# Order of the last tile's router work and place of the slots' weights in a two-layer trunk kernel

## The chip, the cores and the metric

The kernel runs on one core of a Trainium2 chip. The metric is the device time of one execution in microseconds (us); the time before is 1504.18 us, the median of 3 runs (1501.71, 1504.18 and 1509.85). The engines of a core run side by side and meet only at semaphores: PE (TensorE, matmuls and transposes; its weight loads are listed as PEld), DVE (VectorE), ACT (ScalarE), POOL (GpSimd, which here issues the indirect DMAs) and SP (SyncE, which here issues the weight DMAs).

## The reference, cut to what matters

```python
def trunk_layer(x, mods, n1, n2, mix_p, kf, attend, moe_p):
    sh1, sc1, g1, sh2, sc2, g2 = mods
    h = rmsnorm(x, n1) * (1 + sc1) + sh1
    y, k, v = token_mixers(h, *mix_p, kf, attend)
    x = x + g1 * y
    h = rmsnorm(x, n2) * (1 + sc2) + sh2
    x = x + g2 * hier_moe(h, *moe_p)
    return x, k, v

def hier_moe(h, rc_w, rc_b, rf_w, rf_b, e_gate, e_up, e_down):
    lc = (t @ rc_w + rc_b).astype(jnp.float32)        # 4 groups
    grp = lax.top_k(lc, 1)[1][:, 0]
    lf = (t @ rf_w + rf_b).reshape(N, N_GROUPS, EXPERTS_PER_GROUP)
    top_l, top_i = lax.top_k(lf[rows, grp], TOP_K)    # 2 of 8 experts
    gw = jax.nn.softmax(top_l, axis=-1) * pg[:, None]
    ...
    return (jax.nn.silu(xb @ e_gate[e]) * (xb @ e_up[e])) @ e_down[e]   # per block of slots
```

There are 2 layers, 640 tokens (512 latent, 128 context) of 1024 numbers, and 32 experts with a hidden width of 256. All is float32.

## The kernel before, in words

The program is written out by hand: every engine has its own list of instructions in the order in which the code stands, and semaphores connect them. No scheduler moves anything. An engine that waits for a semaphore holds up all that stands behind the wait on it.

The change touches one stretch, which occurs once in each layer. The 640 tokens are five tiles of 128, numbered 0 to 4. For each tile the output projection (PE, L1348) gives the new x. ACT and DVE normalise it, PE transposes it (`columns_of_x`, L1048), and ACT and DVE write the modulated columns into hT (ACT L1530, DVE L1857). Then:

- `router(t)`, PE L1313: 16 matmul instructions give 36 logits for each token of the tile.
- `rows_of_h(t)`, PE L1336: hT is transposed back into rows. ACT copies them into `htok` (L1743) and starts a DMA that stores them in DRAM as h_scratch (ACTq L1746). Call this the store of tile t.
- `choose_group(t)` (DVE L2153 to L2161) and `choose_experts(t)` (DVE L2167 to L2178) pick the group and the two experts of each token.
- `ranks(t)`, PE L1321 and L1322: matmuls that count a token's rank within its expert. They wait for `choose_experts(t)`.
- `place(t)`, DVE L2185 to L2190, and `entries(t)`, PE L1328: one-hots and a matmul that write which token sits in which slot of an expert.
- After tile 4, DVE writes the slot table `tabs` (L2229). POOL waits for this table and for all stores of h_scratch (`hs_st`), and then gathers 64 slots of expert 0 and of expert 1 by indirect DMA (L884).
- DVE makes the one-hots of all slots and the weighted one-hots (L2241, L2242), PE multiplies them (L1383, L1386), and DVE copies the result, the weight of every slot, into `wsl` (L2244).

Then come 28 static expert blocks and a loop for what overflows. In block n, PE transposes the gathered rows (`rows_in`, L1393) and ACT copies them (L1773). PE does gate and up (`gate_up`, L1402), ACT the SiLU (L1780), DVE the product (L2321). PE transposes it (`hidden_in`, L1409), DVE copies (L2323), PE does the down projection (`down`, L1417), and DVE scales the result by `geff` (L2329), which `slot_gates` (L2313, L2314) has made from wsl. POOL scatters it (L889) and issues further gathers. Within block n, PE does `rows_in` of block n + 1 between `gate_up` and `hidden_in`. SP issues a 1 MB gate and a 1 MB up weight load after each `gate_up`, and a 1 MB down weight load after each `down`.

Of the kernel before, what the change touches and what calls it, by code (L numbers as in the profile page):

```python
# [101 lines left out]
def trunk(nc, io, out):  # L102
    ctx = ExitStack()
    with ctx:
# [153 lines left out]
        kept_slot = at(work, 6144, 2 * NT, P)  # L258
# [295 lines left out]
        def norm_event(l, n, t):  # L554
            return 10 * l + 5 * n + t
# [388 lines left out]
        def _(pe):  # L944
# [132 lines left out]
            for l in range(DEPTH):  # L1077
# [292 lines left out]
                pe.wait_ge(h_act, norm_event(l, 1, NT))  # L1370
                pe.wait_ge(h_dve, norm_event(l, 1, NT))
                pe.wait_ge(hs_ev, nth(l, hs_ev, 2 * (NT - 1)))
                rows_of_h(NT - 1)
                router(NT - 1)
# [5 lines left out]
                pe.wait_ge(ro_w, l + 1)  # L1380
                for q in range(2):
                    for t in range(NT - 1):
                        mm(ps[:, 4, 0:NE], kept_slot[:, q * NT + t, :], ohw[:, q * NT + t, :],  # L1383
                           start=(q + t == 0), stop=(q * NT + t == 2 * NT - 2))
                for q in range(2):
                    last = mm(ps[:, 4, NE:2 * NE], kept_slot[:, q * NT + NT - 1, :], ohw[:, q * NT + NT - 1, :],  # L1386
                              start=(q == 0), stop=(q == 1))
                last.then_inc(ro_wm, 1)
# [34 lines left out]
                for n in range(NSTAT):  # L1423
# [33 lines left out]
                    if n + 1 < NSTAT:  # L1457
                        pe.wait_ge(xg_in[1 - s], nth(l, xg_in[1 - s], 16 * ((n + 1) // SLOTS + 1)))
                        rows_in(1 - s).then_inc(xt_mm, 1)
                    else:  # L1460
# [366 lines left out]
        def _(dve):  # L1827
# [13 lines left out]
            def row(ap, n):  # L1841

                return ap.rearrange("p (b a) -> p b a", b=1).to_broadcast([P, n, ap.shape[1]])
# [138 lines left out]
            for l in range(DEPTH):  # L1982
# [231 lines left out]
                root(l, 1, NT - 1).then_inc(st_dg, 1)  # L2214
                choose_experts(NT - 2)
                modulate(l, 1, NT - 1, 1)
# [23 lines left out]
                w10 = wgt_[:, :, :].rearrange("p q t -> p (q t)")  # L2240
                V.tensor_tensor(kept_slot[:, :, :], row(iota, 2 * NT), bc(sr, P), ALU.is_equal)  # L2241
                V.tensor_tensor(ohw[:, :, :], ohe, bc(w10, NE), ALU.mult).then_inc(ro_w, 1)  # L2242
                dve.wait_ge(ro_wm, nth(l, ro_wm, 2))
                step(V.tensor_copy(wsl[:, :, 0:NE], ps[:, 4, 0:2 * NE].rearrange("p (g n) -> p g n", g=2)))  # L2244
                dve.wait_ge(gate_in, nth(l, gate_in, 48))
# [71 lines left out]
                for n in range(NSTAT):  # L2317
                    s = n % SLOTS
                    slot_gates(s, wsl[:, :, n])
# [3 lines left out]
                    V.tensor_copy(he[:, s, :, :].rearrange("p k t -> p (k t)"), ps[:, 2, 0:2 * BR]).then_inc(he_ok, 1)  # L2323
                    if n + 1 == NSTAT and l > 0:
                        dve.wait_ge(over_clear, l)
# [111 lines left out]
```

## Time and profile before

| | |
|---|---|
| median of 3 runs | 1504.18 us |
| the profiled execution | 1504.9 us |
| its span, first to last instruction | 1503.1 us |
| PE busy | 1267.5 us (84%) |
| DVE busy | 695.3 us (46%) |
| ACT busy | 330.4 us (22%) |
| POOL busy | 261.8 us (17%) |
| mean granted TensorE clock | 0.928 of full speed |

The profiled execution is 0.7 us above the median and 1.8 us longer than its own span. The stretch in question lies at about 450 to 488 us in the first layer and at about 1180 to 1219 us in the second. A layer's 28 static blocks take some 250 us in the first layer and some 230 us in the second.

### The profile page before, as it was taken

How to read it: one execution, taken by the hardware profiler on the slowest of the kernel's cores; microseconds unless marked ns; L12 is line 12 of the kernel's file. 1: busy time of each engine (PE TensorE's matmuls, PEld its weight loads, DVE VectorE, ACT ScalarE, POOL GpSimd, SP SyncE). 2: the span in 40 equal slices, each digit the busy share in tenths (PEclk: the TensorE clock that was granted, in tenths of full speed). 3: DMA queues.
4: the chain of work that ended last, by engine and by line, in shares of the span. 5: the costliest groups of instructions: out<-in, count | busy, mean ns of one | idle time of the engine just before them, and what ended most of it. 6: DMA issues, size and time to landing. Idle time of an engine off the chain costs nothing.

```text
span 1503.1 us, 17386 instructions
## 1 busy us (share of the span) xinstructions
PE 1267.5 (84%) x6662; PEld 739.4 (49%) x6662; DVE 695.3 (46%) x1544; ACT 330.4 (22%) x663; POOL 261.8 (17%) x265
## 2 busy tenths in 40 slices
PE   3899998988997888999883999898799788888880
PEld 1456474455555445555441466544555554454440
DVE  3327456365353554553334077454725524343335
ACT  4411124310332111111114011442013311111112
POOL 4210110001001233232230017100000022322220
PEclk9999999999995999999996899999999789999895
DMA  9747330064017999999988430204420679999975
GB/s 351 278 175 259 140 109 28 29 208 147 15 58 246 385 370 409 382 412 392 402 340 338 194 112 21 88 28 123 172 112 28 257 292 418 418 417 418 415 307 219
DMA packets 74101, 357.49 MB, mean 238 GB/s; under 512 B 13261, under 2 KB 22091, under 8 KB 38824
## 3 DMA queue, kind: packets, MB, share of 16 engines
q1 hardware_dynamic: 58588, 323.34, 55.5%
q0 software_dynamic: 12704, 22.03, 4.0%
q10 hardware_dynamic: 2732, 11.08, 1.9%
q8 instruction: 50, 0.82, 0.2%
q14 instruction: 27, 0.22, 0.0%
HBM read 339.31 MB, written 31.23 MB: 247 GB/s over the span
## 4 chain that ended last, share of the span: by engine, by line
PE 64%; DMA 14%; DVE 12%; issue 4%; ACT 3%; POOL 1%; SPq 1%; ACTq 0%; POOLq 0%; DVEq 0%
PE ps L1348 9%; PE ps L1402 9%; PE ps L1417 8%; DMA work<-h_scratch,tabs 5%; PE ps L1188 5%; PE ps L1093 4%; DMA ring<-in_ada_w 3%; PE ps L1149 3%; PE ps L957 2%; PE ps L1120 2%; PE ps L1281 2%; DMA work<-h_scratch,icol 2%; PE ps L1409 2%; DMA work<-y_scratch 2%; PE ps L1010 1%
## 5 line engine op out<-in xcount | busy, mean ns | idle before, releaser
L1402 PE MATMUL ps<-ring,work 128*64 128x256 f32 x1312 | 156.9, 394 | 2.9 <-ACT work L1773 1.5
L1417 PE MATMUL ps<-ring,work 128*64 128x512 f32 x456 | 127.9, 687 | 28.5 <-DVE work L2323 18.8
L1348 PE MATMUL ps<-ring,yT 128*128 128x512 f32 x320 | 141.0, 595 | 1.0 <-DVE yT L2138 1.0
L1402 PEld LDWEIGHTS ps<-ring,work 128*64 128x64 f32 x1312 | 101.5, 144 | 74.4 <-issue 31.9
L889 POOL DMA_INDIRECT y_scratch<-work,tabs x56 | 66.2, 1183 | 313.5 <-DVE work L2329 313.5
L884 POOL DMA_INDIRECT work<-h_scratch,tabs x60 | 64.9, 1082 | 288.9 <-DVE tabs L2229 258.9
L2329 DVE TENSOR_TENSOR work<-ps,yT 128x512 f32<-128x512 f32 x56 | 38.7, 692 | 137.9 <-PE ps L1417 137.9
L2015 DVE SCALAR_TENSOR_TENSOR work<-work,prmT 128x655 f32<-128x655 f32 x120 | 97.8, 898 | 0.0
L1348 PEld LDWEIGHTS ps<-ring,yT 128*128 128x128 f32 x320 | 59.5, 190 | 70.3 <-issue 68.4
L1188 PE MATMUL ps<-hT,ring 128*128 128x512 f32 x192 | 90.9, 617 | 1.1 <-DVE ring L2032 1.1
L1780 ACT ACTIVATE work<-ps 64x256 f32<-64x256 f32 x56 | 21.1, 376 | 295.2 <-PE ps L1402 295.1
L1402 PE MATMUL ps<-inv_s,work 128*64 128x256 f32 x320 | 72.9, 381 | 0.5 <-DMA mix_s<-in_exp_up 0.5
L1402 PE MATMUL ps<-mix_s,work 128*64 128x256 f32 x320 | 73.0, 381 | 0.0
L1093 PE MATMUL ps<-hT,ring 128*128 128x512 f32 x128 | 68.5, 617 | 1.7 <-POOL hT L855 1.7
L1417 PEld LDWEIGHTS ps<-ring,work 128*64 128x64 f32 x456 | 31.2, 149 | 74.9 <-issue 43.8
L957 PE MATMUL ps<-ring,c_act 128*32 128x512 f32 x320 | 47.3, 676 | 16.7 <-DMA ring<-in_ada_w 16.6
L1773 ACT ACTIVATE work<-ps 128x512 f32<-128x512 f32 x70 | 41.8, 597 | 86.0 <-PE ps L1393 86.0
L863 POOL TENSOR_TENSOR yT<-yT 128x512 f32<-128x512 f32 x4 | 31.7, 7929 | 163.3 <-ACT yT L1644 163.3
L1402 PEld LDWEIGHTS ps<-inv_s,work 128*64 128x64 f32 x320 | 44.1, 138 | 32.6 <-issue 13.3
L2321 DVE TENSOR_TENSOR work<-work,ps 64x256 f32<-64x256 f32 x56 | 23.8, 425 | 76.7 <-ACT work L1780 76.0
L1188 PEld LDWEIGHTS ps<-hT,ring 128*128 128x128 f32 x192 | 35.4, 194 | 45.3 <-issue 43.5
L1393 PE MATMUL ps<-sq,work 128*128 128x128 f32 x280 | 46.1, 288 | 12.4 <-DMA work<-h_scratch,tabs 7.9
(395 smaller groups left out, 2099.4 us busy)
## 6 DMA issues: line engine op xcount, KB each, us to landing
ring<-in_exp_down SPq DMA_DIRECT2D x57, 1024.0 KB, 11.5
ring<-in_exp_gate SPq DMA_DIRECT2D x41, 1024.0 KB, 9.7
ring<-in_exp_up SPq DMA_DIRECT2D x41, 1024.0 KB, 12.7
ring<-in_ada_w SPq DMA_DIRECT2D x40, 1024.0 KB, 7.9
inv_s<-in_exp_gate SPq DMA_DIRECT2D x20, 1024.0 KB, 9.6
mix_s<-in_exp_up SPq DMA_DIRECT2D x20, 1024.0 KB, 12.7
ring<-in_w_in SPq DMA_DIRECT2D x16, 1024.0 KB, 8.3
fwd_s<-in_exp_down SPq DMA_DIRECT2D x11, 1024.0 KB, 16.9
```

The source lines that it names most:

```text
L884: pool.indirect_dma_start(xg[:, s, :], None, H_half, bass.IndirectOffsetOnAxis(ap=rows.bitcast(U32), axis=0), bounds_check=2 * T - 1, oob_ ...
L889: pool.indirect_dma_start(Y_half, bass.IndirectOffsetOnAxis(ap=rows.bitcast(U32), axis=0), ye[:, s, :], None, bounds_check=2 * T * TOPK - ...
L957: last = mm(ps[32 * g:32 * g + 32, 5, :], c_act[:, k, :], w[:, 512 * g:512 * g + 512], start=(k == 0), stop=(k == KC - 1))
L1093: mm(ps[:, m, :], lhs, hT[:, k, 0:LS], start=(k == 0), stop=(k == KC - 1))
L1149: mm(ps[:, bank, :], lhs, hT[:, k, 0:LS], start=(k == 0), stop=(k == KC - 1))
L1188: last = mm(ps[:, 7, :], wh[m // 2][:, k, m % 2 * P:(m % 2 + 1) * P], hT[:, k, 0:LS], start=(k == 0), stop=(k == KC - 1))
L1348: last = mm(ps[:, (4, 6)[n % 2], :], yT[:, k, t * P:(t + 1) * P], wo[k // 2][:, k % 2, h * HALF:(h + 1) * HALF], start=(k == 0), stop=(k = ...
L1393: last = tr(ps[:, 0, k * P:(k + 1) * P], xg[:, s, k * P:(k + 1) * P], ident)
L1402: last = mm(ps[BR * q:BR * q + BR, 1, 0:FE], xe[:, s, kb, BR * h:BR * h + BR], w[q][:, k, :], start=(k == 0), stop=(k == KC - 1))
L1417: last = mm(ps[BR * h:BR * h + BR, 3, :], he[:, s, k, :], wd[:, k, HALF * h:HALF * h + HALF], start=(k == 0), stop=(k == 1))
L1773: return A(xe[:, s, :, :], ps[:, 0, :].rearrange("p (k t) -> p k t", k=4), ACT.Copy)
L2015: V.scalar_tensor_tensor(out=acc[:, c, :], in0=glu[:, c, j:j + CONV], scalar=prmT[:, c, j:j + 1], in1=acc[:, c, :], op0=ALU.mult, op1=ALU. ...
```

## The change

Three edits, each in both layers:

1. On PE, `router(4)` stands ahead of `rows_of_h(4)`; before, it stood behind. On DVE, the modulation of tile 4 stands ahead of `choose_experts(3)`; before, behind.
2. The matmuls of the slots' weights (L1383, L1386) leave their place ahead of `rows_in(0)`. They are now done in block 0, behind `rows_in(1)` and ahead of `hidden_in(0)`. The copy into wsl and the `slot_gates` of block 0 follow there on DVE.
3. The one-hots L2241 and L2242 wait for the first gather to land (`xg_in[0]`), and `kept_slot` lies at another place in `work`, over `htok`, which all stores have left by then.

```diff
-        kept_slot = at(work, 6144, 2 * NT, P)
+        kept_slot = at(work, 4736, 2 * NT, P)
@@ PE
                 ranks(NT - 2)
-                pe.wait_ge(h_act, norm_event(l, 1, NT))
-                pe.wait_ge(h_dve, norm_event(l, 1, NT))
+                router(NT - 1)
                 pe.wait_ge(hs_ev, nth(l, hs_ev, 2 * (NT - 1)))
                 rows_of_h(NT - 1)
-                router(NT - 1)
                 entries(NT - 2)
                 ranks(NT - 1)
                 entries(NT - 1)
...
-                pe.wait_ge(ro_w, l + 1)
-                for q in range(2):
-                    for t in range(NT - 1):
-                        mm(ps[:, 4, 0:NE], kept_slot[:, q * NT + t, :], ohw[:, q * NT + t, :],
...
+                def slot_weights():
+
+                    pe.wait_ge(ro_w, l + 1)
...
                         rows_in(1 - s).then_inc(xt_mm, 1)
+                        if n == 0:
+                            slot_weights()
@@ DVE
                 choose_group(NT - 2)
                 root(l, 1, NT - 1).then_inc(st_dg, 1)
+                modulate(l, 1, NT - 1, 1)
                 choose_experts(NT - 2)
-                modulate(l, 1, NT - 1, 1)
                 place(NT - 2)
...
+                dve.wait_ge(xg_in[0], nth(l, xg_in[0], 16))
                 V.tensor_tensor(kept_slot[:, :, :], row(iota, 2 * NT), bc(sr, P), ALU.is_equal)
                 V.tensor_tensor(ohw[:, :, :], ohe, bc(w10, NE), ALU.mult).then_inc(ro_w, 1)
-                dve.wait_ge(ro_wm, nth(l, ro_wm, 2))
-                step(V.tensor_copy(wsl[:, :, 0:NE], ps[:, 4, 0:2 * NE].rearrange("p (g n) -> p g n", g=2)))
-                dve.wait_ge(gate_in, nth(l, gate_in, 48))
...
-                    slot_gates(s, wsl[:, :, n])
+                    if n:
+                        slot_gates(s, wsl[:, :, n])
...
+                    if n == 0:
+                        dve.wait_ge(ro_wm, nth(l, ro_wm, 2))
+                        step(V.tensor_copy(wsl[:, :, 0:NE], ps[:, 4, 0:2 * NE].rearrange("p (g n) -> p g n", g=2)))
+                        dve.wait_ge(gate_in, nth(l, gate_in, 48))
+                        slot_gates(s, wsl[:, :, n])
```

PE, from the choice of tile 3 to block 0 (the first rows, L1321 and L1322, are `ranks(3)`; L1313 is `router(4)`, L1336 `rows_of_h(4)`, L1383 and L1386 the slots' weights, L1393 `rows_in`, L1402 `gate_up`, L1409 `hidden_in`):

```order
 L1321 MATMUL ps<-route,sq 128x32
 L1322 MATMUL ps<-route,sq 128x32
+L1313 MATMUL ps<-wr,hT 128x36 x8
 L1336 MATMUL ps<-sq,hT 128x128 x8
-L1313 MATMUL ps<-wr,hT 128x36 x8
 L1328 MATMUL ps<-work 128x64 x2
```

The router's matmuls pass the eight transposes, but `ranks(3)` still stands ahead of both.

Also PE, from the last count over all tiles (L1379 before, L1377 after) to block 0:

```order
-L1379 MATMUL ps<-route,sq 128x32
+L1377 MATMUL ps<-route,sq 128x32
+L1393 MATMUL ps<-sq,work 128x128 x4
+L1402 MATMUL ps<-ring,work 64x256 x16
+L1393 MATMUL ps<-sq,work 128x128 x4
 L1383 MATMUL ps<-yT,work 128x32 x8
 L1386 MATMUL ps<-yT,work 128x32 x2
-L1393 MATMUL ps<-sq,work 128x128 x4
-L1402 MATMUL ps<-ring,work 64x256 x16
-L1393 MATMUL ps<-sq,work 128x128 x4
 L1409 MATMUL ps<-sq,work 128x64 x2
 L1417 MATMUL ps<-ring,work 64x512 x4
```

The ten matmuls of the slots' weights (two instructions each in the trace) leave the place ahead of block 0's transposes for the place ahead of its `hidden_in`.

DVE before, around the modulation of tile 4 (L1857), from the root of its norm (L1849) to `place(3)` (L2185):

```order
L1849 RECIPROCAL stat<-stat 128x1
L2167 TENSOR_REDUCE route<-route 128x1
L2168 SCALAR_TENSOR_TENSOR route<-route,iota 128x32
L2170 TENSOR_REDUCE route<-route 128x1
L2171 TENSOR_SCALAR route<-iota,route 128x32
L2173 SCALAR_TENSOR_TENSOR route<-route 128x32
...
L2175 TENSOR_TENSOR route<-route 128x32
L2178 TENSOR_TENSOR route<-route 128x32
L1857 TENSOR_SCALAR hT<-ps,gain,mods 128x128 x4
L2185 TENSOR_TENSOR work<-route,iota 128x128
```

DVE after, the same place (line numbers are 2 higher there):

```order
L1851 RECIPROCAL stat<-stat 128x1
L1859 TENSOR_SCALAR hT<-ps,gain,mods 128x128 x4
L2169 TENSOR_REDUCE route<-route 128x1
L2170 SCALAR_TENSOR_TENSOR route<-route,iota 128x32
L2172 TENSOR_REDUCE route<-route 128x1
L2173 TENSOR_SCALAR route<-iota,route 128x32
L2175 SCALAR_TENSOR_TENSOR route<-route 128x32
...
L2177 TENSOR_TENSOR route<-route 128x32
L2180 TENSOR_TENSOR route<-route 128x32
L2187 TENSOR_TENSOR work<-route,iota 128x128
```

The four modulation instructions pass the eleven of `choose_experts(3)`, the last of which releases `ranks(3)`.

## Rows read from the trace of the kernel before

**Rows 1.** Timeline, layer 0, before the table (start us, duration us, engine line operation)

```profile
449.83 0.17 DVE L2167 TENSOR_REDUCE route<-route 128x1 f32<-128x32 f32 x1
...
452.28 0.19 DVE L2178 TENSOR_TENSOR route<-route 128x32 f32<-128x32 f32 x1
...
453.22 1.37 DVE L1857 TENSOR_SCALAR hT<-ps,gain,mods 128x128 f32<-128x128 f32 x4 [0.75 <-PE ps L1048]
453.26 0.61 PE L1322 MATMUL ps<-route,sq 128*128 128x32 f32 x2
...
455.82 1.94 PE L1336 MATMUL ps<-sq,hT 128*128 128x128 f32 x8 [1.94 <-ACT work L1743]
...
457.34 3.54 PEld L1313 LDWEIGHTS ps<-wr,hT 128*128 128x128 f32 x16
...
458.89 0.33 ACTq L1746 DMA_DIRECT2D h_scratch<-work  x1
```

**Rows 2.** Timeline, layer 0, from the table to the first rows

```profile
468.45 0.28 DVE L2229 SCALAR_TENSOR_TENSOR tabs<-ps,iota,yT 128x64 int32<-128x64 f32 x1
...
469.47 1.49 DVE L2241 TENSOR_TENSOR work<-iota,route 128x1280 f32<-128x1280 f32 x1
469.69 2.26 POOL L884 DMA_INDIRECT work<-h_scratch,tabs  x1 [6.58 <-DVE tabs L2229]
...
472.26 1.02 POOL L884 DMA_INDIRECT work<-h_scratch,tabs  x1 [0.31 <-issue]
...
475.50 0.90 PEld L1393 LDWEIGHTS ps<-sq,work 128*128 128x128 f32 x4
```

**Rows 3.** Chain of waits, layer 0: router of tile 3, weights of the slots

```profile
446.63 1.72 PE ps L1313 x16
...
471.42 3.62 PE ps L1383 x16
475.04 0.85 PE ps L1386 x4
```

**Rows 4.** Timeline, layer 1, the same places

```profile
1183.74 1.36 DVE L1857 TENSOR_SCALAR hT<-ps,gain,mods 128x128 f32<-128x128 f32 x4
...
1188.22 3.54 PEld L1313 LDWEIGHTS ps<-wr,hT 128*128 128x128 f32 x16
...
1200.47 2.30 POOL L884 DMA_INDIRECT work<-h_scratch,tabs  x1 [252.33 <-DVE tabs L2229]
...
1207.36 0.72 PEld L1393 LDWEIGHTS ps<-sq,work 128*128 128x128 f32 x4 [0.74 <-DMA work<-h_scratch,tabs]
```

**Rows 5.** Stores L1746: the last two of layer 0 (455:460), then 399:452

```profile
DMA to landing us min/median/max: 8.2/8.8/9.5
```

```profile
DMA to landing us min/median/max: 2.6/2.6/2.6
```

**Rows 6.** Gathers L884: 469:471, 472:479, 1203:1204

```profile
DMA to landing us min/median/max: 3.9/3.9/3.9
```

```profile
DMA to landing us min/median/max: 3.2/3.3/3.4
```

```profile
DMA to landing us min/median/max: 4.6/4.6/4.6
```

**Rows 7.** By stretch: busy per engine, PEclk, DMA share, GB/s (last three)

```profile
469.00:470.00 1.00, 0.00 (x0) 0.00 (x0) 0.90 (x4) 0.00 (x0) 0.31 (x1) 0.50 1.09 203
471.00:472.00 1.00, 0.58 (x3) 0.58 (x3) 0.36 (x1) 0.00 (x0) 0.95 (x1) 0.50 0.06 12
480.00:484.00 4.00, 3.95 (x26) 2.08 (x23) 0.11 (x1) 0.39 (x2) 0.00 (x0) 0.76 0.06 24
1199.00:1204.00 5.00, 2.10 (x11) 1.97 (x11) 3.01 (x8) 0.00 (x0) 3.23 (x2) 0.50 1.02 385
1240.00:1432.00 192.00, 166.74 (x1124) 92.32 (x1120) 74.89 (x185) 23.33 (x48) 54.45 (x48) 0.94 1.01 417
```

**Rows 8.** Timeline, layer 0, block 0

```profile
484.37 0.45 PE L1409 MATMUL ps<-sq,work 64*128 64x64 f32 x2 [0.42 <-DVE work L2321]
```

More of the change, by code:

```diff
@@ L1379, in _ @@
                 mm(ps[:, 4, 96:96 + NE], ones, before[:, NT, :], start=True, stop=True).then_inc(ro_wm, 1)
-                pe.wait_ge(ro_w, l + 1)
-                for q in range(2):
-                    for t in range(NT - 1):
-                        mm(ps[:, 4, 0:NE], kept_slot[:, q * NT + t, :], ohw[:, q * NT + t, :],
[L1384 to L1388, printed above, removed]
+                def slot_weights():
+                    pe.wait_ge(ro_w, l + 1)
+                    for q in range(2):
+                        for t in range(NT - 1):
+                            mm(ps[:, 4, 0:NE], kept_slot[:, q * NT + t, :], ohw[:, q * NT + t, :],
+                               start=(q + t == 0), stop=(q * NT + t == 2 * NT - 2))
+                    for q in range(2):
+                        last = mm(ps[:, 4, NE:2 * NE], kept_slot[:, q * NT + NT - 1, :], ohw[:, q * NT + NT - 1, :],
+                                  start=(q == 0), stop=(q == 1))
+                    last.then_inc(ro_wm, 1)
                 def rows_in(s):
```

## The prediction

> **What bounds the kernel now.** I read the chain of waits through the two stretches that the change touches, then the timeline of each, then DMA landings and the DMA's load by stretch. The reader is to see three limits in turn.
>
> From the choice of tile 3 to the slot table, work passes serially between PE, ACT and DVE. In layer 0, `choose_experts(3)` runs from 449.83 to 452.47, the modulation of tile 4 from 453.22 to 454.59, the transposes of `rows_of_h(4)` from 455.82, and the router's weight loads from 457.34 [rows 1]. The table starts at 468.45 and the first gather at 469.69 [rows 2].
>
> From the table to the first rows, two branches run beside each other: the gather, and the slots' weights on DVE and PE. In layer 0 the gather lands 3.9 us after its start [rows 6], at 473.6, but PE is with the slots' weights until 475.04 + 0.85 = 475.9 [rows 3]; the first rows' load overlaps their end and starts at 475.50, with no wait [rows 2]. In layer 1 the first rows wait 0.74 us for the gather, until 1207.36 [rows 4]. So the weights end last in layer 0 and the gather in layer 1.
>
> Behind that, the blocks run with the DMA engines full: over 192 us of layer 1 they move 417 GB/s at a share of 1.01 [rows 7].
>
> **Part 1, the router ahead of its transposes.** The router needs only the modulation, which ends at 454.59, so it could start 2.7 us earlier than it does. But the order shows `ranks(3)` still ahead of it, and `ranks(3)` waits for `choose_experts(3)`, which DVE now does behind the modulation. DVE used to do it while it would have waited for PE's columns anyway; now that time is idle. In layer 0: modulation ends 454.59; the choice takes 452.47 - 449.83 = 2.64, so it ends at about 457.25; a twentieth for the hand-over; `ranks(3)` takes 0.9 to 1.0 (between the choice's end at 452.47 and 453.87 lie a part of the columns and both groups [rows 1]; two pairs of instructions at the same low clock, 0.43 + 0.55 by their weight loads). The router starts at about 458.3 instead of 457.34: +1.0 us. In layer 1: 1183.74 + 1.36 = 1185.10, + 2.64 + 0.05 + 0.98 = 1188.8 instead of 1188.22 [rows 4]: +0.6. What follows the router up to the table (choice of tile 4, ranks, place, entries) is the same, and the transposes and `entries(3)` fit on PE while DVE chooses for tile 4. So the table comes 1.0 and 0.6 us later.
>
> Every instruction issued by the moved step counts. The store of tile 4 follows the transposes, which now start after the router's 3.54 us of loads, at 461.9, instead of 455.82. Before, the store's DMA was issued at 458.89, 3.07 after the transposes' start [rows 1]; now at about 464.95, and in layer 1 at 1188.8 + 3.54 + 3.07 = 1195.4. POOL's gather waits for that store. How long it takes to land depends on load: 2.6 us in a quiet stretch, 8.2 and 9.5 us beside the expert weights [rows 5].
>
> Layer 0: bounds 464.95 + 2.6 = 467.6 (no limit, since the table is ready at 469.7) and 464.95 + 9.5 = 474.5. The engines are still full at 469 to 470 but empty from 471 [rows 7], and no new weights are issued in between, so I take the end of this traffic, 471.0. Layer 1: full from 1199 through 1204 [rows 7], so I take 8.2 us: 1203.6; bounds 1198.0 (no limit) and 1204.9.
>
> **Part 2, the slots' weights out of the way.** L2241 and L2242 no longer run beside the first gather's issue. The first gathers take POOL 2.26 and 2.30 us, beside L2241 (1.49 us); the next one 1.02 [rows 2, 4]. I credit the gather with the landing of those in quiet stretches, 3.2 to 3.4 us, instead of 3.9 [rows 6]. The Trainium skill, GPSIMD Engine Reference, section Key points, says that POOL shares its SBUF interfaces with VectorE and contends with VectorE instructions that have two SBUF inputs. L2241 is one, and the trace agrees by those two durations, though a first issue could also be slow by itself. By the rule the issue takes 1.0 and the landing 3.3; if the slow issue stayed, the landing would too (3.9), and the sum would be about 1 us higher.
>
> The gather starts 0.96 us after the end of what it waits for (468.73 to 469.69 [rows 2]).
> - Layer 0: 471.0 + 0.96 + 3.3 = 475.2 against 475.50: -0.3. Bounds: without the store's limit 468.73 + 1.0 + 0.96 + 3.2 = 473.9, -1.6; with the late store 474.5 + 0.96 + 3.9 = 479.3, +3.8.
> - Layer 1: 1203.6 + 0.9 + 3.5 = 1208.0 against 1207.36: +0.6. Bounds: without the store 1200.47 + 0.6 + 4.6 [rows 6] = 1205.7, -1.7; with a late one 1204.9 + 0.9 + 4.6 = 1210.4, +3.0.
>
> **Part 3, the slots' weights in block 0.** These are 20 instructions. Before, they took 3.62 + 0.85 = 4.47 us at the low level of PE's clock [rows 3] (granted 0.50, 1.2 GHz). In block 0 they come behind `rows_in(1)`, at 484.37 - 0.42 = 483.95 [rows 8], where the clock has risen again: the stretch 480 to 484 has 0.76 on average [rows 7]. At the high level (2.4 GHz) 16 like instructions, router(3), take 1.72 us [rows 3], so 20 take 2.15. PE was idle there for 0.42 us until `hidden_in(0)` at 484.37 [rows 8], while ACT and DVE made the product. That gap hides 0.42; the rest, +1.7 us, is on the path: `hidden_in`, its copy, `down` and the `gate_up` of block 1 stand behind on PE. The new work on DVE (copy to wsl, two gates, about 1.5 us) lies beside `down(0)`, eight instructions of 128x512, so it costs nothing; without that cover it would delay the product of block 0 by under 1 us. The one-hots wait for the gather, last 2 us and are beside `rows_in(0)` and `gate_up(0)`, which fill PE up to 483 [rows 7, 8]: nothing. POOL's second gather no longer shares with them either, and has time until the end of `gate_up(0)`. SP in layer 1 issues the weights of block 3 after both `rows_of_h` and router, 2 us later than before; they are needed some 30 us later: nothing.
>
> Does a delay in block 0 reach the end? A late `down(0)` also sends the scatter and SP's next down weights later. Where the loop is limited by the DMA stream, a hole in the stream is lost too. I pass it on whole: +1.7 in each layer. Bounds: 0 (the stream has slack) and 4.47 - 0.42 = 4.05 (all at the low clock).
>
> **Sum.** Layer 0: -0.3 + 1.7 = +1.4. Layer 1: +0.6 + 1.7 = +2.3. Together +3.7 us. The profiled execution took 1504.9, which makes 1508.6; it lay 0.7 above the median of the runs, so I predict 1507.9. A change of under 0.5%, 7.5 us, can't be told from none here.
>
> **Rivals.**
> - *The store is no limit.* It lands before the table, since it has less traffic ahead than at 456. Then the gather comes 1.6 and 1.7 us earlier than before, which cancels the block's 1.7 each: 3.4 - 3.3 = +0.1, 1504.3. For it: weights issued at 450 have mostly landed by 465. Against it: the DMA share of 1.0 at 469 to 470 and until 1204 [rows 7].
> - *The DMA stream hides block 0.* The loop's end is set by bytes at 417 GB/s [rows 7] and the 1.7 us go into slack: -0.3 + 0.6 = +0.3, 1504.5, and with the first rival -3.3, 1500.9. Against it: the stream starts only with the end of `gate_up(0)`, and from 471 on the engines are nearly idle, so block 0 is where the stream has no backlog to live on.
> - *The clock stays low (slower).* Before, PE had the slots' weights from 471.4 to 475.9, right ahead of block 0; now it is idle there, some 6 us, until the gather lands. If the rise that came within 480 to 484 comes only after block 0's `hidden_in`, the 20 instructions cost 4.47 instead of 2.15 (+2.3), and the last 1.4 us of `gate_up(0)` that ran at the high level double (+1.4). That is 3.7 us per layer: 3.7 + 7.4 = +11.1, 1515.3. It decides if the rise comes later than 2 us after its old place. For it: the granted clock is 0.50 in all stretches of rows 7 up to `gate_up(0)`, so nothing is left of the high level to keep. Against it: it was 0.50 at 471 to 472 too, with the narrow weight matmuls running, and they had not raised it when they ended; it rose only in `gate_up(0)`. The Trainium skill, TensorE: Matmul & The Clock Gate, Part 1, says that activity releases the throttle; by it, idling instead of 4.5 us of work could move the rise.
> - *The router starts early after all.* This needs `ranks(3)` not to wait for the choice. Then the store leaves at 461.3 and 1191.8, the gather lands about 1.2 and 1 us earlier than before, and the total is +1.2, 1505.4. The order speaks against it.
>
> **How the numbers follow.** The sum as forecast 0.55 (its own range 1505 to 1511); store no limit 0.18; stream hides block 0, 0.14; clock low 0.08; router early 0.02; other 0.03. The range goes from 1501.5 (both gains together nearly reached) to 1513 (one layer with the low clock or the late store), and leaves out the case of both layers. Faster by over 0.5% needs more than both gains: 0.03. Slower by over 0.5% is the clock case and the tail of late stores: 0.10. Within: 0.87.
>
> **What would show it.** Router's loads in layer 0 about 4.9 us behind the start of the modulation or more, behind L1322. Store of tile 4 issued about 6 us later, and landing behind the table. First gather 1.0 to 1.1 us on POOL. `rows_in(0)` waits for the gather in both layers. L1383 and L1386 together about 2.2 us. `hidden_in(0)` 8.9 us behind `rows_in(0)`'s start in layer 0 becomes 10.6. I am wrong if the store lands long before the table, if the 20 instructions take over 3 us, or if the layers' blocks take as long as before from `hidden_in(0)` on plus or minus more than 3 us.

## The result, and the profile after

| | before | after |
|---|---|---|
| median of 20 runs | 1505.8 us | 1510.82 us |
| lowest to highest | 1501.2 to 1512.18 | 1499.35 to 1518.37 |
| span of the profiled execution | 1503.1 us | 1506.8 us |
| mean granted TensorE clock | 0.928 | 0.934 |

The ratio after to before is 1.0031, with a 95% interval of 1.0016 to 1.0045. That is +4.7 us (+2.4 to +6.8), where +3.7 was forecast. It is inside the 0.5% that was called no change, but its interval does not reach zero: the loss is small and real. The time itself is 1510.82 us where 1507.9 was forecast. Of these 2.9 us, 1.6 come from the starting point: the kernel before has a median of 1505.8 us over 20 runs and had 1504.18 over the 3 that the forecast started from.

Both executions have to be compared from a common point, since they differ by some microseconds before the changed stretch. I take the start of tile 4's columns (L1048) as zero, and the start of block 1's SiLU (L1780 before, L1782 after), where its `gate_up` has ended, as the end. Timeline of the kernel before, layer 0 and then layer 1 (start us, duration us, engine line operation; idle time ahead of it and what ended it in brackets):

```profile
451.24 1.09 PE L1048 MATMUL ps<-sq,work 128*128 128x128 f32 x4 [1.61 <-ACT work L1515]
490.64 0.38 ACT L1780 ACTIVATE work<-ps 64x256 f32<-64x256 f32 x1 [6.06 <-PE ps L1402]
...
1182.59 1.06 PE L1048 MATMUL ps<-sq,work 128*128 128x128 f32 x8 [1.61 <-ACT work L1515]
1221.71 0.38 ACT L1780 ACTIVATE work<-ps 64x256 f32<-64x256 f32 x1 [6.05 <-PE ps L1402]
```

That is 39.4 us in layer 0 and 39.1 in layer 1. The timeline of the kernel after, layer 0 (its lines are 2 higher on ACT and on DVE up to the gather; L1377 was L1379):

```profile
447.79 1.07 PE L1048 MATMUL ps<-sq,work 128*128 128x128 f32 x8 [1.61 <-ACT work L1517]
448.90 1.37 DVE L1859 TENSOR_SCALAR hT<-ps,gain,mods 128x128 f32<-128x128 f32 x4 [2.43 <-PE ps L1048]
452.89 0.63 PE L1321 MATMUL ps<-route,sq 128*128 128x32 f32 x2 [4.03 <-DVE route L2180]
453.69 3.53 PEld L1313 LDWEIGHTS ps<-wr,hT 128*128 128x128 f32 x16
460.25 0.33 ACTq L1748 DMA_DIRECT2D h_scratch<-work  x1
464.81 0.28 DVE L2231 SCALAR_TENSOR_TENSOR tabs<-ps,iota,yT 128x64 int32<-128x64 f32 x1
468.36 1.12 POOL L884 DMA_INDIRECT work<-h_scratch,tabs  x1 [8.90 <-DMA h_scratch<-work]
471.13 0.71 PEld L1393 LDWEIGHTS ps<-sq,work 128*128 128x128 f32 x4 [6.37 <-DMA work<-h_scratch,tabs]
473.01 6.01 PE L1402 MATMUL ps<-ring,work 128*64 128x256 f32 x32 [0.77 <-ACT work L1775]
479.44 1.87 PE L1383 MATMUL ps<-yT,work 128*128 128x32 f32 x16
481.15 0.61 PE L1386 MATMUL ps<-yT,work 128*128 128x32 f32 x4
481.69 0.45 PE L1409 MATMUL ps<-sq,work 64*128 64x64 f32 x2
487.96 0.38 ACT L1782 ACTIVATE work<-ps 64x256 f32<-64x256 f32 x1 [7.72 <-PE ps L1402]
```

Layer 1:

```profile
1190.73 3.53 PEld L1313 LDWEIGHTS ps<-wr,hT 128*128 128x128 f32 x16
1197.29 0.33 ACTq L1748 DMA_DIRECT2D h_scratch<-work  x1
1201.81 0.28 DVE L2231 SCALAR_TENSOR_TENSOR tabs<-ps,iota,yT 128x64 int32<-128x64 f32 x1
1207.56 1.07 POOL L884 DMA_INDIRECT work<-h_scratch,tabs  x1 [256.89 <-DMA h_scratch<-work]
1211.01 0.71 PEld L1393 LDWEIGHTS ps<-sq,work 128*128 128x128 f32 x4 [9.25 <-DMA work<-h_scratch,tabs]
1212.89 6.41 PE L1402 MATMUL ps<-ring,work 128*64 128x256 f32 x32 [0.77 <-ACT work L1775]
1228.25 0.38 ACT L1782 ACTIVATE work<-ps 64x256 f32<-64x256 f32 x1 [7.72 <-PE ps L1402]
```

The reader is to see four things. First, PE is idle for 4 us ahead of `ranks(3)`, which ends when DVE has done the choice of tile 3 (L2180), and the router starts behind it. Second, what ends POOL's idle time at the first gather is no longer the table (`tabs` [rows 2, 4]) but the store of h_scratch: 3.3 us behind the table's end in layer 0, 5.5 in layer 1, where 0.9 to 1.0 was the hand-over before. Third, the gather is issued in 1.12 and 1.07 us instead of 2.26 and 2.30 [rows 2, 4]. Fourth, block 0 now holds the 20 matmul instructions, and its `gate_up` takes 6.01 and 6.41 us.

The landing of the last store (L1748), in layer 0 and then in layer 1:

```profile
DMA to landing us min/median/max: 7.2/7.2/7.2
```

```profile
DMA to landing us min/median/max: 9.5/9.5/9.5
```

The distances from the columns' start, in us, where the columns themselves take 1.94 or 1.07 according to the clock (so a layer can shift by 0.9 for that alone):

| | before, layer 0 / 1 | after, layer 0 / 1 |
|---|---|---|
| router's loads start | 6.1 / 5.6 | 5.9 / 5.9 |
| last store issued | 7.7 / 7.2 | 12.5 / 12.5 |
| table written (start) | 17.2 / 16.7 | 17.0 / 17.0 |
| first gather starts on POOL | 18.5 / 17.9 | 20.6 / 22.7 |
| first rows' loads on PE | 24.3 / 24.8 | 23.3 / 26.2 |
| SiLU of block 1 | 39.4 / 39.1 | 40.2 / 43.4 |

The last line gives +0.8 and +4.3, in all +5.1, which is the measured +4.7 within its interval. It is made up like this (us, after less before):

| part of the stretch | layer 0 | layer 1 |
|---|---|---|
| columns to first rows' loads | -0.9 | +1.4 |
| first rows' loads to start of `gate_up(0)` | -0.2 | 0.0 |
| `gate_up(0)`, to start of `rows_in(1)` | +0.2 | +1.2 |
| `rows_in(1)` to start of `hidden_in(0)`, where the 20 instructions now stand | +1.7 | +1.7 |
| `hidden_in(0)` to SiLU of block 1 | 0.0 | 0.0 |

Outside the two stretches the profiled executions take 1424.6 us before and 1423.2 after. That fits a loss that is made inside them, but one trace of each kernel can't prove it: over the twelve traces used here this rest lies between 1418.9 and 1433.3 us.

### The profile page after: what moved, and what is told of

It reads as the page before. It is cut to its first block, busy times and chain, and to the rows that moved or that the text cites. A ratio compares the mean times of both kernels' runs of the same rounds, so it can differ in the third digit from the quotient of the medians.

```text
span 1506.8 us, 17386 instructions
## 1 busy us (share of the span) xinstructions
PE 1259.1 (84%) x6662; PEld 733.9 (49%) x6662; DVE 695.4 (46%) x1544; ACT 330.1 (22%) x663; POOL 259.0 (17%) x265
## 4 chain that ended last, share of the span: by engine, by line
PE 65%; DMA 14%; DVE 11%; issue 4%; ACT 3%; POOL 1%; SPq 1%; ACTq 0%; POOLq 0%; DVEq 0%
PE ps L1402 10%; PE ps L1348 9%; PE ps L1417 8%; PE ps L1188 5%; DMA work<-h_scratch,tabs 5%; PE ps L1093 4%; DMA ring<-in_ada_w 4%; PE ps L1149 3%; PE ps L957 2%; PE ps L1120 2%; PE ps L1281 2%; PE ps L1409 2%; DMA work<-y_scratch 1%; PE ps L1010 1%; PE ps L1195 1%
## 5 line engine op out<-in xcount | busy, mean ns | idle before, releaser
L1402 PE MATMUL ps<-ring,work 128*64 128x256 f32 x1312 | 160.5, 400 | 3.2 <-DMA ring<-in_exp_up 1.7
L1417 PE MATMUL ps<-ring,work 128*64 128x512 f32 x456 | 127.7, 686 | 30.7 <-DVE work L2324 19.8
L1402 PEld LDWEIGHTS ps<-ring,work 128*64 128x64 f32 x1312 | 103.5, 147 | 78.1 <-issue 37.9
L884 POOL DMA_INDIRECT work<-h_scratch,tabs x60 | 62.4, 1040 | 291.5 <-DMA h_scratch<-work 265.8
L1782 ACT ACTIVATE work<-ps 64x256 f32<-64x256 f32 x56 | 21.0, 375 | 304.7 <-PE ps L1402 304.6
L1402 PE MATMUL ps<-inv_s,work 128*64 128x256 f32 x320 | 72.3, 379 | 1.3 <-DMA mix_s<-in_exp_up 1.3
L1402 PE MATMUL ps<-mix_s,work 128*64 128x256 f32 x320 | 72.4, 379 | 0.0
L1393 PE MATMUL ps<-sq,work 128*128 128x128 f32 x280 | 45.9, 287 | 26.4 <-DMA work<-h_scratch,tabs 21.3
L957 PE MATMUL ps<-ring,c_act 128*32 128x512 f32 x320 | 47.4, 677 | 17.2 <-DMA ring<-in_ada_w 17.1
L1402 PEld LDWEIGHTS ps<-inv_s,work 128*64 128x64 f32 x320 | 43.7, 137 | 31.9 <-issue 12.9
## 6 DMA issues: line engine op xcount, KB each, us to landing
fwd_s<-in_exp_down SPq DMA_DIRECT2D x11, 1024.0 KB, 16.7
```

The source lines that it names most:

```text
L884: pool.indirect_dma_start(xg[:, s, :], None, H_half, bass.IndirectOffsetOnAxis(ap=rows.bitcast(U32), axis=0), bounds_check=2 * T - 1, oob_ ...
L957: last = mm(ps[32 * g:32 * g + 32, 5, :], c_act[:, k, :], w[:, 512 * g:512 * g + 512], start=(k == 0), stop=(k == KC - 1))
L1393: last = tr(ps[:, 0, k * P:(k + 1) * P], xg[:, s, k * P:(k + 1) * P], ident)
L1402: last = mm(ps[BR * q:BR * q + BR, 1, 0:FE], xe[:, s, kb, BR * h:BR * h + BR], w[q][:, k, :], start=(k == 0), stop=(k == KC - 1))
L1417: last = mm(ps[BR * h:BR * h + BR, 3, :], he[:, s, k, :], wd[:, k, HALF * h:HALF * h + HALF], start=(k == 0), stop=(k == 1))
```

## The experiments

For each run the sum of the two distances to block 1's SiLU, less that of before (78.5), is called the local difference. It comes from one profiled execution of each kernel, and two things move it that no edit touches: the columns (1.94 or 1.07 us) and `gate_up(0)` (more on that behind the table of all runs). A ratio is always to the kernel before, and in us it is a share of 1505.

**e1, edit 1 alone.**

```diff
 (kernel before)
-                rows_of_h(NT - 1)
                 router(NT - 1)
+                rows_of_h(NT - 1)
 ...
+                modulate(l, 1, NT - 1, 1)
                 choose_experts(NT - 2)
-                modulate(l, 1, NT - 1, 1)
```

> Edit 1 alone: the router ahead of its transposes and the modulation ahead of the choice of tile 3; the slots' weights stay ahead of block 0. Theory S (the late store costs): the store of tile 4 is issued some 5 to 6 us later in both layers and lands behind the table; POOL waits for it. Layer 1 loses the 1.4 us by which the first rows came later in the changed kernel, layer 0 about 0.5, since there the slots' weights end last and are 0.3 to 1 us later: +2 us in all, ratio 1.0013. Theory B (only the weights in block 0 cost): no difference, 1.000.

Ratio 1.001 (0.9987 to 1.0034). The interval tells neither theory apart; the trace does. Layer 1 of e1:

```profile
1202.69 0.28 DVE L2227 SCALAR_TENSOR_TENSOR tabs<-ps,iota,yT 128x64 int32<-128x64 f32 x1
1205.66 3.62 PE L1381 MATMUL ps<-yT,work 128*128 128x32 f32 x16 [2.89 <-DVE yT L2240]
1209.07 1.08 POOL L884 DMA_INDIRECT work<-h_scratch,tabs  x1 [258.51 <-DMA h_scratch<-work]
1212.38 1.12 PE L1391 MATMUL ps<-sq,work 128*128 128x128 f32 x4 [2.25 <-DMA work<-h_scratch,tabs]
```

The slots' weights are done in time, and then PE waits 2.25 us for a gather that POOL could not start before the store had landed. Local differences +0.3 and +3.3. Of the +3.3, 1.9 are the first rows, which come at 26.7 us instead of 24.8, and 1.4 a longer `gate_up(0)` (6.60 us instead of 5.19). The first part is the store's cost, as theory S says; the second was not in the expected +2. The first gather is issued in 1.08 us (1.19 in layer 0), although the one-hots stand ahead of the gather here: by the time POOL is released the 1.49 us compare is over (at 472.72 in layer 0, where the gather starts at 472.92).

**e2, edits 2 and 3 alone.**

```diff
 (kernel after)
-                router(NT - 1)
                 rows_of_h(NT - 1)
+                router(NT - 1)
 ...
                 choose_experts(NT - 2)
+                modulate(l, 1, NT - 1, 1)
```

> Edits 2 and 3 alone: the slots' weights in block 0 and their one-hots behind the first gather; router and store as before. Both theories: block 0 gets 1.7 us longer in each layer, and up to 1.2 more where its gate_up starts at the low clock. Theory S: the store is in time, so the gather starts as early as before and is issued in 1.0 us instead of 2.3; the first rows come 2 to 2.9 us earlier in layer 0 and 0 to 1.2 in layer 1: +0.4 to +2 us in all, ratio 1.0003 to 1.0013, under the changed kernel. Theory B: the whole of the measured loss, +4.7 us, ratio 1.003. Theory P (the first issue of POOL is slow by itself): its first gather takes 2.3 us here too; under S with the shared SBUF interface it takes 1.0 to 1.1.

Ratio 0.9998 (0.9974 to 1.0023), under the changed kernel's 1.0031, though the two intervals overlap a little. Theory B, which wanted the whole loss here (1.003), is outside the interval and falls. Theory P falls too: the first gather is issued in 1.11 and 1.08 us. Local differences -2.3 and +2.1. Layer 1 of e2:

```profile
1194.77 1.08 POOL L884 DMA_INDIRECT work<-h_scratch,tabs  x1 [252.12 <-DVE tabs L2233]
1196.15 1.04 POOL L884 DMA_INDIRECT work<-h_scratch,tabs  x1 [0.30 <-issue]
1201.92 0.72 PEld L1395 LDWEIGHTS ps<-sq,work 128*128 128x128 f32 x4 [8.39 <-DMA work<-h_scratch,tabs]
```

The gather starts at the table, as before, and is issued 1.2 us faster; but it lands 7.1 us after its start, so nothing of the 1.2 arrives. Layer 0's takes 2.9 us (18.1 to 21.1). That contradicts my expectation for layer 1. It should not have: the first gather of layer 1 had been as slow in the kernel before (1200:1202),

```profile
DMA to landing us min/median/max: 6.8/6.8/6.8
```

and the 4.6 us on which I had built are those of the second one, issued at 1203.08. A possible reason is that in layer 1 the gather shares the DMA engines with weight loads; f2 and f5 below test it.

**e3, the changed kernel with DVE's order as before.**

```diff
 (kernel after)
-                modulate(l, 1, NT - 1, 1)
                 choose_experts(NT - 2)
+                modulate(l, 1, NT - 1, 1)
```

> The changed kernel with DVE's order as before (choice of tile 3, then modulation), so that the count of tile 3 does not hold the router up. The router starts 2.7 us earlier than before, and the store of tile 4 is issued about 2.4 us later than before instead of 5 to 6. Theory S: POOL still waits for the store, but 2 to 3 us less; first rows 2.6 us earlier than before in layer 0 and 1.0 in layer 1, block 0 longer by 1.7 to 2.9 in each: -0.2 to +2 us against before, ratio 0.9999 to 1.0013. Theory B: as the changed kernel, ratio 1.003.

Ratio 0.9994 (0.9977 to 1.0011); local -2.1 and +1.2. Layer 0 of e3:

```profile
452.31 3.43 PEld L1313 LDWEIGHTS ps<-wr,hT 128*128 128x128 f32 x16 [0.82 <-ACT hT L1532]
458.77 0.33 ACTq L1748 DMA_DIRECT2D h_scratch<-work  x1
463.33 0.28 DVE L2231 SCALAR_TENSOR_TENSOR tabs<-ps,iota,yT 128x64 int32<-128x64 f32 x1
467.73 1.11 POOL L884 DMA_INDIRECT work<-h_scratch,tabs  x1 [9.75 <-DMA h_scratch<-work]
```

The router starts 2.6 us behind the columns' start instead of 5.9, and the table comes 3.4 us earlier than in the changed kernel; the gather then starts 4.1 us behind the table's end, where the hand-over alone takes 0.9 to 1.0, because the store has not landed. So the swap on DVE took the router's gain. Giving it back, about 2.5 of the table's 3.4 us reach the gather, which starts at 18.0 instead of 20.6; against the kernel before, whose gather starts at 18.5, nearly all of the router's gain is lost in the wait for the store.

**e4, PE computes while it waits for the gather.**

```diff
 (kernel after)
                 mm(ps[:, 4, 96:96 + NE], ones, before[:, NT, :], ...)
+                for _ in range(3):
+                    mm(ps[:, 6, :], ident, X[:, 0, 0:HALF], start=True, stop=True)
```

> The changed kernel with three more matmuls of 128x512 on PE behind the last count (L1377), whose result nobody reads: PE computes while it would wait for the first gather. Theory C (block 0 also pays for the clock): gate_up of block 0, 6.0 and 6.4 us in the changed kernel, comes near the 3.6 us of later blocks, rows_in(0) 0.4 us faster; about -5 us against the changed kernel, that is about 0 against before, ratio 0.9995 to 1.0005, less what the added matmuls outlast the gather in layer 0 (up to 1 us). If the clock does not matter: as the changed kernel, 1.003.

Ratio 1.0024 (1.0007 to 1.004): no gain that can be told from the changed kernel. Layer 0 of e4, timeline and then by stretch (busy of PE, PEld, DVE, ACT, POOL; clock; DMA share; GB/s):

```profile
468.41 4.75 PE L1379 MATMUL ps<-X,sq 128*128 128x512 f32 x6
475.01 0.66 PE L1395 MATMUL ps<-sq,work 128*128 128x128 f32 x4 [1.86 <-DMA work<-h_scratch,tabs]
476.44 6.66 PE L1404 MATMUL ps<-ring,work 128*64 128x256 f32 x32 [0.77 <-ACT work L1777]
```

```profile
472.00:474.00 2.00, 1.15 (x3) 0.30 (x1) 0.00 (x0) 0.00 (x0) 1.53 (x2) 0.93 0.02 5
476.00:478.00 2.00, 1.56 (x8) 0.98 (x10) 0.97 (x2) 1.67 (x2) 1.00 (x1) 0.50 0.13 49
```

The added work did raise the clock, to 0.93 at 472 to 474, but it ended 1.86 us before the gather landed, and at 476 to 478 the clock was back at 0.50 when `gate_up(0)` began. It stayed at the low level through nearly all of it (0.73 at 482 to 483, 1.00 from 483 on), and `gate_up(0)` took 6.66 us. The first rows in between had still run at the high level, in 0.66 us. In layer 1, with 5.6 us idle behind the added work, `gate_up(0)` took 5.91. Local +1.2 and +4.9. Theory C is neither shown nor refuted by this run: the work was too short for the wait. The Trainium skill, TensorE: Matmul & The Clock Gate, Part 1, says that the default state is throttled and activity releases it; the run agrees, and shows the level lost again just behind the activity, with 1.86 and 0.77 us idle on either side of the first rows.

**f2, the changed kernel with the weight loads held back.** e2's slow gather raised the question whether store and gather are late because of the 3 MB (block 1) and, in layer 1, 2 MB more (block 3) of weight loads that share the DMA engines with them.

```diff
 (kernel after, SP)
-                gate_up_next(1)
-                down_next(1)
                 sp.wait_ge(gate_out, nth(l, gate_out, 64))
                 for h in range(2):
                     ... g2h ...
+                sp.wait_ge(xg_in[0], nth(l, xg_in[0], 16))
+                gate_up_next(1)
+                down_next(1)
```

> The changed kernel, and SP holds back the weight loads of block 1 (both layers) and of block 3 (layer 1), 3 and 5 MB, until the first gather has landed. So the store of tile 4 and the gather meet little other traffic. Theory S (the store is late because it shares the DMA engines with those loads): the store lands in about 3 us instead of 7.2 and 9.5, POOL waits for the table again, the gather lands in about 3 us: first rows some 21 us behind the start of tile 4's columns in both layers, instead of 23.3 and 26.2. That is 2.3 and 5 us: about -2.5 us against before, ratio 0.998 to 0.999, and -7 against the changed kernel. Theory D (the DMA stream of the blocks takes back what is loaded later): the first rows come earlier, but later blocks wait for weights, and the time is that of the changed kernel, 1.003.

Ratio 0.9982 (0.9958 to 1.0005), against 1.0031 for the same kernel without the hold. Local -1.4 and +0.8, where the changed kernel has +0.8 and +4.3. Layer 1 of f2, and the landing of its last two stores:

```profile
1202.44 0.28 DVE L2232 SCALAR_TENSOR_TENSOR tabs<-ps,iota,yT 128x64 int32<-128x64 f32 x1
1203.61 1.08 POOL L885 DMA_INDIRECT work<-h_scratch,tabs  x1 [256.12 <-DVE tabs L2232]
1207.02 1.12 PE L1394 MATMUL ps<-sq,work 128*128 128x128 f32 x4 [4.50 <-DMA work<-h_scratch,tabs]
```

```profile
DMA to landing us min/median/max: 2.6/2.6/2.6
```

The store takes 2.6 us instead of 9.5, POOL is released by the table again, and the gather lands in 3.4. It is the same program on PE, DVE, ACT and POOL; only what else the DMA engines had to do was moved. That shows the cause of the store's delay. Theory D (later blocks take it back) would give 1.003, which is outside the interval.

**f5, edits 2 and 3 alone with the hold.** (The hold as in f2, on e2.)

> Edits 2 and 3 alone (slots' weights in block 0, router and store as before) with the same hold. Theory S: layer 0 as without the hold, first rows 21 us behind the columns; layer 1 also at 21 instead of 25: -4 us against edits 2 and 3 alone, ratio against before 0.997 to 0.9985. Theory D: 1.000.

Ratio 0.9995 (0.9975 to 1.0014). Local -1.7 and -1.3: the first rows of layer 1 come at 21.7 instead of e2's 25.1 (21 was expected). That is -3.0 us locally, of which the ratio shows -0.8 (-3.8 to +2.1); the interval holds both the full passing on and none.

**f3, e3 with the hold.** The router right behind the modulation, the store early and alone.

> The same hold with DVE's order as before, so that the router starts right behind the modulation. Table 3 us earlier than in the changed kernel, store issued 9 to 10 us behind the columns' start and landed before the table: gather from 14.6, first rows at 17.6 to 18.5 in both layers. Theory S: about 6 us less than before in layer 0 and 6.5 in layer 1, less 1.7 to 2.5 each for block 0: -8 us, ratio 0.9945 (0.993 to 0.997). Theory D: 0.999 to 1.001.

Ratio 0.9929 (0.9908 to 0.9949), that is -10.7 us: 1496.15 us, faster than both kernels. Local -5.8 and -4.1. Layer 0 of f3:

```profile
457.31 0.33 ACTq L1749 DMA_DIRECT2D h_scratch<-work  x1
461.86 0.28 DVE L2232 SCALAR_TENSOR_TENSOR tabs<-ps,iota,yT 128x64 int32<-128x64 f32 x1
463.10 1.12 POOL L885 DMA_INDIRECT work<-h_scratch,tabs  x1 [6.59 <-DVE tabs L2232]
465.99 1.12 PE L1394 MATMUL ps<-sq,work 128*128 128x128 f32 x4 [4.05 <-DMA work<-h_scratch,tabs]
```

The first rows start 17.8 us behind the columns' start (448.17), 24.3 before [rows 2]. Every condition was needed, since the interval of each kernel that lacks one lies above f3's: the swap on DVE undone (f2), the loads held (e3), the router ahead (f5), the slots' weights out of the way (g1, below). No run holds the loads in the kernel before with nothing else changed, so what the hold alone is worth is not measured.

**f4, f3 with added matmuls.** One of 128x512 ahead of tile 4's columns, two behind the last count.

```diff
+                mm(ps[:, 5, :], ident, X[:, 0, 0:HALF], start=True, stop=True)
                 columns_of_x(l, 1, NT - 1, (4, 1))
 ...
+                for _ in range(2):
+                    mm(ps[:, 6, :], ident, X[:, 0, 0:HALF], start=True, stop=True)
```

> The kernel of the run before (router right behind the modulation, weight loads held), with matmuls of 128x512 whose result nobody reads: one on PE ahead of the columns of tile 4, two behind the last count, where PE would wait. Theory C (the low clock costs in this stretch): router loads 1.75 instead of 3.5 us, gate_up of block 0 under 5 us, 2 to 4 us per layer less: ratio 0.990 to 0.993. If the clock falls anyhow, or the added matmuls get in the way: as the run before it, or up to 1 us per layer more.

Ratio 0.9928 (0.99 to 0.9957), 1493.06 us: not to be told from f3's. For block 0 theory C is now borne out in the trace; the router's loads take 2.77 and 3.04 us, not the 1.75 that it wanted. Layer 0 of f4:

```profile
455.11 2.77 PEld L1314 LDWEIGHTS ps<-wr,hT 128*128 128x128 f32 x16 [0.82 <-ACT hT L1536]
469.57 0.66 PE L1397 MATMUL ps<-sq,work 128*128 128x128 f32 x4 [0.45 <-DMA work<-h_scratch,tabs]
470.99 3.67 PE L1406 MATMUL ps<-ring,work 128*64 128x256 f32 x32 [0.77 <-ACT work L1779]
```

With only 0.45 us idle ahead of the first rows (0.92 in layer 1), `gate_up(0)` takes 3.67 us in both layers, against 4.99 and 5.08 in f3. Local -8.2 and -5.5. In layer 1 part of it is lost in block 0's `down`, 3.08 instead of 1.94 us, in a stretch (1199 to 1202) where the granted clock was 0.67. Nothing in this run shows why it fell there.

**g2, only the first of the added matmuls.**

> Router right behind the modulation, hold, slots' weights in block 0, and of the matmuls whose result nobody reads only the one ahead of the columns of tile 4. If that one keeps PE's clock up through the router, the first rows come 0.6 to 1.5 us earlier in each layer, and the time is 1 to 3 us under the kernel without it (ratio about 0.992); the rest of the gain with all three added matmuls was then block 0's. If the clock falls anyhow: 0.993.

Ratio 0.9935 (0.9911 to 0.996). The router's loads take 3.19 us instead of 3.5 in layer 0 (2.77 in f4), and the first rows come at 17.6 and 18.4: 0.2 to 0.3 earlier in layer 0 and 0.7 in layer 1, where f3's columns had run at the low level (1.94 us against 1.09 here). That added matmul brings little; f4's local gain over f3 was mostly block 0's.

**g1, router and hold alone, slots' weights ahead of block 0.**

```diff
 (kernel before; and the hold as in f2)
-                rows_of_h(NT - 1)
                 router(NT - 1)
+                rows_of_h(NT - 1)
```

> The kernel before with two things alone: PE's router of tile 4 ahead of its transposes (DVE's order kept, so the router starts right behind the modulation), and the weight loads of blocks 1 and 3 held until the first gather has landed. The slots' weights stay ahead of block 0. It tells whether edits 2 and 3 pay at all. Theory W (they do not, once the store is out of the way): the table comes at 13.7 us behind the columns, the slots' weights end 7.1 us later, at 20.8, and block 0 is then 1.7 us or more shorter than with them inside: within 1.5 us of the kernel with everything (router behind the modulation, hold, weights in block 0), ratio against before 0.993 to 0.996. Theory V (they do pay): 3 us or more slower than that kernel, 0.9955 or above.

Ratio 0.998 (0.9955 to 1.0006). Its interval and f3's, 0.9908 to 0.9949, do not meet, so theory V holds: edits 2 and 3 pay once the router is early and the loads are held. Layer 0 of g1:

```profile
466.50 1.49 DVE L2240 TENSOR_TENSOR work<-iota,route 128x1280 f32<-128x1280 f32 x1
466.72 2.26 POOL L885 DMA_INDIRECT work<-h_scratch,tabs  x1 [6.60 <-DMA h_scratch<-work]
```

Here the one-hots stand beside the gather's issue again, and that takes 2.26 us (2.29 in layer 1), though the table comes 4.5 us earlier than in the kernel before. In e1, where the compare had ended, it took 1.19 and 1.08. So it is the overlap with the compare, and not the first issue as such. It passes on to the landing: 4.0 and 4.6 us in g1, 2.8 and 3.4 in f3, both with the loads held. Local differences -3.8 and -3.5, where f3 has -5.8 and -4.1. The 7.3 us of local gain show as 3.0 (-0.9 to 6.8) in the time; the excess of 0.5 us over the interval I can't account for. Nor does the trace say why f3 is faster: of the 2.6 us between the two local differences, `gate_up(0)` alone makes 3.0, and 5.1 of the 7.7 us between the two ratios appear in neither stretch. That edits 2 and 3 pay is measured; how they pay is not shown.

All runs in one table (local difference against the ratio's share of 1505 us):

| run | local, layers 0 + 1 | measured, with interval | `gate_up(0)`, layer 0 / 1, us | PE idle ahead of `rows_in(0)`, us |
|---|---|---|---|---|
| kernel before | | | 5.79 / 5.19 | 0 / 0.6 |
| changed kernel | +0.8 +4.3 = +5.1 | +4.7 (+2.4 to +6.8) | 6.01 / 6.41 | 6.2 / 9.1 |
| e1 | +0.3 +3.3 = +3.7 | +1.5 (-2.0 to +5.1) | 5.44 / 6.60 | 0 / 2.3 |
| e2 | -2.3 +2.1 = -0.2 | -0.3 (-3.9 to +3.5) | 5.20 / 5.32 | 4.2 / 8.3 |
| e3 | -2.1 +1.2 = -0.9 | -0.9 (-3.5 to +1.7) | 5.54 / 6.45 | 7.2 / 8.5 |
| e4 | +1.2 +4.9 = +6.1 | +3.6 (+1.1 to +6.0) | 6.66 / 5.91 | 1.9 / 5.6 |
| f2 | -1.4 +0.8 = -0.6 | -2.7 (-6.3 to +0.8) | 6.05 / 6.66 | 4.1 / 4.5 |
| f5 | -1.7 -1.3 = -3.0 | -0.8 (-3.8 to +2.1) | 5.59 / 5.33 | 4.0 / 4.4 |
| f3 | -5.8 -4.1 = -9.9 | -10.7 (-13.8 to -7.7) | 4.99 / 5.08 | 4.1 / 4.5 |
| f4 | -8.2 -5.5 = -13.7 | -10.8 (-15.1 to -6.5) | 3.67 / 3.67 | 0.5 / 0.9 |
| g2 | -5.3 -4.9 = -10.2 | -9.8 (-13.4 to -6.0) | 5.68 / 5.06 | 4.0 / 4.5 |
| g1 | -3.8 -3.5 = -7.3 | -3.0 (-6.8 to +0.9) | 6.50 / 6.59 | 0 / 0 |

`gate_up(0)` is the same work in every kernel. How long it takes depends on where in it PE's clock rises, and outside f4 and e4, which have added work just ahead of block 0, that does not follow the idle time: 5.32 us behind 8.3 us idle (e2), 6.59 us behind none (g1). Layer 1 of the kernel before, of e2 and of g1:

```profile
1209.24 5.19 PE L1402 MATMUL ps<-ring,work 128*64 128x256 f32 x32 [0.77 <-ACT work L1773]
1203.81 5.32 PE L1404 MATMUL ps<-ring,work 128*64 128x256 f32 x32 [0.77 <-ACT work L1777]
1204.89 6.59 PE L1401 MATMUL ps<-ring,work 128*64 128x256 f32 x32 [0.77 <-ACT work L1772]
```

So up to 1.7 us per layer of a local difference is where the rise fell in that one execution. The distance from `rows_in(1)` to `hidden_in(0)`, in contrast, is 1.07 or 1.08 us in both layers of every kernel without the 20 instructions and 2.73 or 2.74 in every one with them.

## Why the prediction was right, point by point

- **The router does not start earlier: right.** `ranks(3)` waits for the choice that DVE now does later, and PE is idle for 4 us ahead of it. The delay was put at +1.0 and +0.6. Layer 1 shows +0.3 (5.9 against 5.6): `ranks(3)` took 0.81 us where I had put 0.98, and the first reduction starts 0.1 us before the modulation's end. Layer 0 shows -0.2, because its columns ran at the high clock in that execution and at the low one before; e1, with the low clock there too, has +0.7. e3 shows that the swap on DVE was the cause.
- **The late store becomes the limit: right, and under-sized in layer 1.** Issue about 6 us later was forecast; it is 4.8 and 5.3. Landing at the end of layer 0's traffic was put at 19.8 us behind the columns' start; it is 12.46 + 7.2 = 19.7. In layer 1 I had taken 8.2 us for the landing, the lowest of the loaded ones; it was 9.5. f2 shows that the other traffic makes the difference (2.6 us without it). The loads of block 3, which come 2 us later, I had put at nothing, since nobody needs them soon. But in the kernel before the last store (1189.78) is issued ahead of them (1191.98), and in the changed kernel (1197.29) just behind them (1196.19 and 1196.56). That fits the longer landing in layer 1. It is not shown, since f2 holds them back together with block 1's.
- **The gather's issue gets 1.2 us shorter: right** (1.12 and 1.07). That this arrives as a shorter landing was right for layer 0 (3.9 us before, 2.7 after), and f3 against g1 shows it in both layers. In layer 1 I had misread the rows: the 4.6 us of [rows 6] belong to the second gather, while the first took 6.8 with the slow issue and 7.1 with the fast one (e2), under full traffic. So there the issue was not what the gather waited for, and my lower bound of layer 1, which built on the 4.6, was 2.2 us too low, and with it the time of the rival "store no limit". In the changed kernel the gather starts when that traffic is over and lands in 3.4, close to the 3.5 of my sum.
- **First rows**: forecast -0.3 and +0.6. Measured against the columns' start -0.9 and +1.4. In layer 0 the gather started where it was forecast (20.6 us, forecast 20.7) and landed in 2.7 instead of 3.3. The kernel before had slow columns in layer 0; with fast ones its first rows would come 0.9 earlier (an estimate from 1.94 and 1.07 us), and nothing would be left of the gain. The layer 1 term was too small by 0.8: the landing was 1.3 longer than I had put it, and the store was issued 0.4 earlier.
- **The 20 instructions in block 0 cost 1.7: right, and shown in every trace.** `hidden_in(0)` comes 2.25 us behind their start (479.44 to 481.69), where I had put 2.15. Behind the first rows' loads of layer 0 it comes at 10.6 us, as forecast, and its distance from `rows_in(1)` grows by 1.67 in layer 0 and 1.66 in layer 1. In layer 0 the stretch from the first rows' loads to block 1's SiLU grows from 15.1 to 16.8, by 1.7. In layer 1 it grows from 14.4 to 17.2, by 2.9: `gate_up(0)` takes 6.41 instead of 5.19 us, as the clock rose later. It looks like the slower rival at a third of its price, but the runs do not show that PE's idle time made it: e2 idles 8.3 us there and takes 5.32, and g1, which has the slots' weights right ahead of block 0 as the kernel before has, takes 6.50 and 6.59. I had put nothing for it into the sum. How much of the 1.2 us belongs to the change and how much to this one execution stays open.
- **Passing on whole**: the local difference lies within the measured interval in nine of the eleven kernels; e4's +6.1 is just outside (+6.0) and g1's -7.3 by 0.5. A single one of them can't show it, since the interval is 2 to 4 us to each side; together they speak for it. The rival that the DMA stream hides block 0 is not borne out.
- **Luck in the number**: of the local +5.1, the 20 instructions make 3.3, as forecast. The remaining 1.7, where the sum had 0.3, are a first-rows term that the slow columns of one trace made look smaller and a `gate_up(0)` term that was not in the sum and varies from trace to trace. That the forecast came within 1.0 us of the measured difference is in part luck.
- **The rival "store no limit"** would have been the outcome had nothing else used the DMA engines: f2 is that case, at -2.7 (-6.3 to +0.8), where I had said +0.1.

## What to carry to other kernels

Before moving a step ahead, follow what it is moved past to its last consumer: here the eight transposes fed a store for which the next gather waits, and the wait only changed its name from table to store. When a latency-bound transfer is on the path, look at what else is in the DMA engines at that moment, and hold back bulk loads that have idle time later: the same change went from +4.7 to -2.7 us by that alone, and to -10.7 with the order on DVE restored. Added work kept PE's clock up for block 0 where it ended 0.45 and 0.92 us ahead of the first rows (f4), and not where it ended 1.86 and 5.6 us ahead (e4); even then the time did not fall by an amount that can be told. And before a difference of 1 us between two traces is given a cause, look at the same instructions in the other traces: `gate_up(0)` varied by up to 1.7 us among kernels without added work for no reason that these runs show.

## What the runs showed of the hardware that I had not expected

- The last store of a layer, 512 KB, took 2.6 us in f2, up to 4.9 us in the other kernels with the loads held, and 6.4 to 10.1 us beside weight loads. The first gather of a layer took 2.7 to 3.4 us with little other traffic (4.0 and 4.6 with the slow issue, g1), and 5.6 (e3) and 7.1 (e2) beside weight loads in layer 1, although it is small.
- PE's clock had gone back to 0.50 at the start of `gate_up(0)` after 1.9 and 0.8 us idle with 0.66 us of work between them (e4, layer 0), with 4.75 us of matmuls just ahead. With 0.45 and 0.8 us idle (f4, layer 0) it stayed at the high level.
- The indirect DMA's issue on POOL took 2.26 to 2.30 us in four cases beside a 1.49 us compare on DVE with two SBUF inputs, and 1.07 to 1.19 in all others that were the first of a layer. So these two engines do not meet only at semaphores, as I had said of the engines at the outset.
